# Gate and up blocks of five experts as pairs of seven quarter products, with weight differences on GpSimd and VectorE

## What was changed

Two 128-wide blocks, gate and up of the same 128 hidden units, are a matrix of 1024 x 256; with the expert's tokens cut into two halves they are made as a 2x2 by 2x2 product with seven products in place of eight (the Strassen-Winograd form). Each of the seven has four weight tiles and half of the expert's tokens. This holds for all 11 pairs of the experts of rank 1 to 4 and for pairs 4 to 10 of rank 0, in the first pass. For each pair GpSimd makes two differences of weights (t1 and, in place, b12), VectorE the two others (t2, t4), each of 128x512, for the next pair while the present one is multiplied; ScalarE copies four partial results out of PSUM, VectorE adds three parts and makes two products with the SiLU where it made one. VectorE makes the four sums of inputs of an expert during the down blocks of the one before. These experts' weights are loaded in strips of 64 columns. GpSimd's gathers come one behind each pair's differences, and the results of the expert before leave PSUM in four parts rather than two.

```diff
+    direct = [4] + [0] * (EXPERTS - 1)
+    quick = [(r, j) for r in range(turned_ranks) for j in range(direct[r], KE)]
+    half = lambda r: CAPS[r] // 2
+    differences = lambda n: (t_others[n % 3], t_two, t_others[(n - 1) % 3])
+    banks_of = lambda n, r: [ps[:, bank, 0:half(r)] for bank in ((0, 1, 2), (2, 1, 0))[n % 2]]
...
@@ GpSimd
+                for n in range(len(quick)):
+                    combine(n)
+                    if n + 1 < GATHERS:
+                        fetch(n + 1)
...
+            def combine(n):
...
+                wait_weights(pool, r, j)
+                if n >= 2:
+                    pool.wait_ge(products, product_no(n - 2, P4))
+                give(pool, nc.gpsimd.tensor_tensor(t1, b12, b11, ALU.subtract), combined, combined_no(n, T1))
+                give(pool, nc.gpsimd.tensor_tensor(b12, b22, b12, ALU.subtract), combined, combined_no(n, T3))
@@ TensorE
-                    m.strip = 64 if cap < P else P
+                    m.strip = 64 if cap < P or first_pass(p) and 0 < r < turned_ranks else P
...
+            def pair(r, j):
+                m.strip = 64
...
+                if n:
+                    pe.wait_ge(made_by_dve, made_no[n - 1, "c11"])
+                multiply(m, r1, HK, b11, a11).then_inc(products, 1)
...
+                if n:
+                    pe.wait_ge(made_by_dve, made_no[n - 1, "c21"])
+                pe.wait_ge(combined, combined_no(n, T3))
+                multiply(m, r2, HK, b12, s3).then_inc(products, 1)
...
+                pe.wait_ge(made_by_dve, made_no[n, "t2"])
+                pe.wait_ge(partials, partial_no(n, OF_1))
+                multiply(m, r1, HK, t2, s2, onto=True).then_inc(products, 1)
+                pe.wait_ge(m.evac, base + 2 * j)
+                multiply(m, r3, HK, b21, a12).then_inc(products, 1)
+                pe.wait_ge(partials, partial_no(n, OF_16))
+                multiply(m, r1, HK, t1, s1, onto=True).then_inc(products, 1)
+                pe.wait_ge(made_by_dve, made_no[n, "t4"])
+                multiply(m, r2, HK, t4, a22, onto=True).then_inc(products, 1)
...
+                pe.wait_ge(partials, partial_no(n, OF_165))
+                multiply(m, r1, HK, b22, s4, onto=True).then_inc(m.blocks_done, 2)
@@ ScalarE
+                    take(of_1, r1, OF_1, P1, "c11")
+                    take(of_7, r2, OF_7, P7, "c22")
+                    take(of_16, r1, OF_16, P6, "c21")
+                    if r and 2 <= j < 6:
+                        take_result_part(r - 1, j - 2)
+                    act.wait_ge(m.evac, base + 2 * j)
+                    take(of_165, r1, OF_165, P5)
+                    act.wait_ge(made_by_dve, made_no[n, "c21"])
+                    nc.scalar.activation(silu_t[j % 2][:, 0:CAPS[r]], gated[:, 0:CAPS[r]], ACT.Silu).then_inc(silu, 1)
@@ VectorE
+            def combine(n, which):
...
+                if which == "t2":
+                    dve.wait_ge(combined, combined_no(n, T1))
+                    if n:
+                        dve.wait_ge(products, product_no(n - 1, P6))
+                    give(dve, nc.vector.tensor_tensor(t2, b22, t1, ALU.subtract), made_by_dve, made_no[n, "t2"])
+                else:
+                    if n:
+                        dve.wait_ge(products, product_no(n - 1, P5))
+                    give(dve, nc.vector.tensor_tensor(t4, b21, t2, ALU.subtract), made_by_dve, made_no[n, "t4"])
+
+            def add_parts(r, j):
...
+                if ahead:
+                    combine(n + 1, "t2")
+                dve.wait_ge(products, product_no(n, P2))
+                dve.wait_ge(partials, partial_no(n, OF_1))
+                made(r3, of_1, gated[:, 0:h], "c11")
+                if ahead:
+                    combine(n + 1, "t4")
+                dve.wait_ge(partials, partial_no(n, OF_165))
+                made(of_165, of_7, of_165, "c22")
+                dve.wait_ge(products, product_no(n, P4))
+                made(r2, of_16, gated[:, h:cap], "c21")
+                dve.wait_ge(silu, r * KE + j + 1)
+                nc.vector.tensor_tensor(hid[:, j, h:cap], silu_t[j % 2][:, h:cap], of_165, ALU.mult).then_inc(m.evac, 1)
+                dve.wait_ge(m.blocks_done, base + 2 * j + 2)
+                nc.vector.tensor_tensor(hid[:, j, 0:h], silu_t[j % 2][:, 0:h], r1, ALU.mult).then_inc(m.evac, 1)
```

More of the change, by code:

```diff
@@ L2855, in stage_moe @@
     rows_of = lambda r: out_rows[r % 2][0].rearrange("p a c -> p (a c)")
-    silu_t = [W[:, 16 + i, 0:CAP] for i in range(2)]
+    flat_w = W[:].rearrange("p a c -> p (a c)")
+    late_w = 16 * S
+    silu_t = [flat_w[:, late_w + i * CAP:late_w + (i + 1) * CAP] for i in range(2)]
     out_rows = [(m.HN[:, 4 * i:4 * i + 2, :], m.HN[:, 4 * i + 2:4 * i + 4, :]) for i in range(2)]
@@ L2881, in stage_moe @@
     other_slots = flat[:, after + 2 * S:after + 2 * S + P]
+    direct = [4] + [0] * (EXPERTS - 1)
+    quick = [(r, j) for r in range(turned_ranks) for j in range(direct[r], KE)]
+    number = {pair: n for n, pair in enumerate(quick)}
+    half = lambda r: CAPS[r] // 2
+    by_tile = lambda t, r: t.rearrange("p (k c) -> p k c", c=half(r))
+    s_room = HK * (CAP // 2)
+    s_at = [(flat, after + 2 * S + P + i * s_room) for i in range(3)] + [(flat_w, late_w + 2 * CAP)]
+    sums_of = lambda r: [by_tile(t[:, at:at + HK * half(r)], r) for t, at in s_at]
@@ new lines, in stage_moe @@
+    gated = flat[:, after + 2 * S + P + 3 * s_room:after + 2 * S + P + 3 * s_room + CAP]
+    sgb = m.sgb[:].rearrange("p a c -> p (a c)")
+    part_at = [(sgb, 0), (sgb, CAP // 2), (flat_w, late_w + 2 * CAP + s_room), (flat_w, late_w + 2 * CAP + s_room + CAP // 2)]
+    parts_of = lambda r: [t[:, at:at + half(r)] for t, at in part_at]
+    four = lambda t: t.rearrange("p (k c) -> p k c", c=P)
+    t_two, t_others = four(m.spare[:, 0, :]), (four(m.spare[:, 1, :]), m.sgw[:],
+                                               four(m.pw[:].rearrange("p a c -> p (a c)")))
@@ new lines, in stage_moe @@
+    differences = lambda n: (t_others[n % 3], t_two, t_others[(n - 1) % 3])
+    banks_of = lambda n, r: [ps[:, bank, 0:half(r)] for bank in ((0, 1, 2), (2, 1, 0))[n % 2]]
+    past = dict(m.past)
+    products, partials, combined, inputs, made_by_dve = m.products, m.partials, m.combined, m.inputs, m.added
+    product_no = lambda n, i: past["products"] + 6 * n + i
+    OF_1, OF_7, OF_16, OF_165 = range(1, 5)
+    partial_no = lambda n, i: past["partials"] + 4 * n + i
+    combined_no = lambda n, i: past["combined"] + 2 * n + i
@@ new lines, in stage_moe, with quarters @@
+    inputs_no = lambda r, i: past["inputs"] + 4 * r + i
+    dve_order = []
+    for n, (r, j) in enumerate(quick):
+        ahead = (r, j + 1) in number
+        dve_order += [(n, "t2"), (n, "t4")] if j == direct[r] else []
+        dve_order += [(n + 1, "t2")] if ahead else []
+        dve_order += [(n, "c11")]
+        dve_order += [(n + 1, "t4")] if ahead else []
+        dve_order += [(n, "c22"), (n, "c21")]
+    made_no = {name: past["added"] + i + 1 for i, name in enumerate(dve_order)}
+    def quarters(j):
+        g, u = (four(m.ring[:, (2 * j + i) % SLOTS, 0:D]) for i in range(2))
+        return g[:, 0:HK, :], u[:, 0:HK, :], g[:, HK:, :], u[:, HK:, :]
@@ L2882, in stage_moe, with wait_weights @@
+    def wait_weights(eng, r, j):
+        for b in (2 * j, 2 * j + 1):
+            s = b % SLOTS
+            eng.wait_ge(m.loaded[s], 16 * (uses[s] + r * used[s] + b // SLOTS + 1))
     of_choice, moved, in_range = m.small[:, 3 * ST:5 * ST], m.small[:, 48:48 + 2 * ST], m.small[:, 28:28 + 2 * ST]
@@ L2945, in body, with fetch @@
                 pool.sem_inc(order, 1)
-                for i in range(first_pass(p), GATHERS):
+                def fetch(i):
                     if i > BUFS or not first_pass(p) and i == BUFS:
@@ L2954, in body @@
                 if not first_pass(p):
+                    for i in range(GATHERS):
+                        fetch(i)
                     return
+                for n in range(len(quick)):
+                    combine(n)
+                    if n + 1 < GATHERS:
+                        fetch(n + 1)
                 pool.wait_ge(turned, GATHERS - 1)
@@ L2963, in body @@
                     final.add(m, pool, k)
+            def combine(n):
+                r, j = quick[n]
+                b11, b12, b21, b22 = quarters(j)
+                t1, t2, t4 = differences(n)
+                wait_weights(pool, r, j)
[3 more added lines that the diff above has]
+                give(pool, nc.gpsimd.tensor_tensor(b12, b22, b12, ALU.subtract), combined, combined_no(n, T3))
             def gather(table, at):
@@ L3086, in body @@
                             turn_result(r - 1)
+                        if first_pass(p) and (r, b // 2) in number:
+                            if b % 2 == 0:
+                                pair(r, b // 2)
+                            continue
                         if closing and b >= up:
@@ L3204, in take_result, with take_result_part, store_result @@
```

(63 more changed lines are left out.)

18 lines of the change are left out of this document (added).

## What the kernel has to compute

```python
def swiglu(t, wg, wu, wd):
    return (jax.nn.silu(t @ wg) * (t @ wu)) @ wd

def moe_swiglu(h, router_w, wg, wu, wd):
    t = h.reshape(bsz * s, d)
    logits = (t @ router_w).astype(jnp.float32)
    top_logits, top_idx = lax.top_k(logits, TOP_K)
    top_w = jax.nn.softmax(top_logits, axis=-1)
    gates = jnp.einsum('tk,tke->te', top_w, jax.nn.one_hot(top_idx, N_EXPERTS, dtype=jnp.float32)).astype(h.dtype)
    y = jnp.zeros_like(t)
    for e in range(N_EXPERTS):
        y = y + gates[:, e:e + 1] * swiglu(t, wg[e], wu[e], wd[e])
    return y.reshape(bsz, s, d)
```

## Baseline

| what | value |
|---|---|
| time, median of 3 runs | 1955.49 us (1955.22 to 1956.7) |
| the profiled execution's own time | 1949.73 us |
| its span in the profile | 1947.8 us |
| mean granted TensorE clock | 0.992 |
| TensorE busy, whole span | 1904.4 us (98%) |
| VectorE, ScalarE, GpSimd busy, whole span | 869.9, 567.6, 681.8 us |
| 1362 to 1800 us (experts of rank 0 to 4 and the start of rank 5): TensorE busy | 438.0 of 438 us |
| the same stretch: VectorE, ScalarE, GpSimd busy | 30.5, 71.5, 17.3 us |
| the same stretch: moved by DMA, by part | 227 to 298 GB/s |

### Profiler output for the unedited kernel

How to read it: one execution, slowest core, us unless ns; L and a number is a source line. 1 busy time by engine, 2 the same in 40 slices (tenths; PEclk the granted TensorE clock), 3 DMA queues, 4 the chain that set the end, 5 groups by cost and what they waited for, 6 DMA issues and landing times. The chain is left out here.

```text
span 1947.8 us, 35922 instructions
## 1 busy us (share of the span) xinstructions
PE 1904.4 (98%) x14694; PEld 1581.6 (81%) x14694; DVE 869.9 (45%) x1177; ACT 567.6 (29%) x1210; POOL 681.8 (35%) x590
## 2 busy tenths in 40 slices
PE   8999998999999999999999999999999999999997
PEld 7778643888747888888867888744999999999996
DVE  4898587667425444444336777632200000000023
ACT  1443213455512111110036657532120211111102
POOL 6755432655314434444527777520300000000011
PEclk9999998999999999999999999999999999999999
DMA  9214750322224666631211111101967578778893
GB/s 333 88 55 152 277 187 27 104 86 66 82 67 156 214 212 216 212 124 60 103 65 67 67 67 67 56 12 47 309 214 254 192 248 269 254 262 336 335 347 151
DMA packets 82820, 313.53 MB, mean 161 GB/s; under 512 B 10121, under 2 KB 10641, under 8 KB 82529
## 3 DMA queue, kind: packets, MB, share of 16 engines
q1 hardware_dynamic: 75952, 289.73, 42.3%
q0 software_dynamic: 4464, 14.35, 2.1%
q10 hardware_dynamic: 2241, 7.14, 1.0%
HBM read 301.43 MB, written 9.75 MB: 160 GB/s over the span
## 5 line engine op out<-in xcount | busy, mean ns | idle before, releaser
L259 PE MATMUL banks<-sb_act,sb_ring 128*64 128x112 f32 (+10 forms) x5184 | 685.7, 318 | 1.7 <-DMA sb_ring<-in_w_moe_up 1.0
L259 PEld LDWEIGHTS banks<-sb_act,sb_ring 128*128 128x128 f32 (+1 forms) x5184 | 598.7, 173 | 79.8 <-issue 66.6
L259 PE MATMUL banks<-sb_x_norm,sb_ring 128*128 128x256 f32 (+3 forms) x1616 | 332.5, 405 | 1.5 <-ACT sb_ring L460 1.5
L259 PEld LDWEIGHTS banks<-sb_x_norm,sb_ring 128*128 128x128 f32 (+1 forms) x1616 | 243.0, 171 | 65.2 <-issue 29.7
L3436 DVE TENSOR_TENSOR sb_act<-sb_work,banks 128x192 f32<-128x192 f32 (+7 forms) x88 | 27.1, 308 | 485.3 <-PE banks L259 478.2
L435 POOL TENSOR_TENSOR sb_ring<-sb_ring 128x512 f32<-128x512 f32 x146 | 207.1, 1419 | 101.6 <-PE banks L259 53.4
L259 PE MATMUL banks<-sb_work,sb_ring 128*128 128x256 f32 (+2 forms) x1028 | 223.4, 413 | 9.3 <-DMA sb_ring<-in_w_kv 7.5
L259 PEld LDWEIGHTS banks<-sb_work,sb_ring 128*128 128x128 f32 (+1 forms) x1028 | 149.8, 170 | 61.2 <-issue 40.0
L2969 POOL DMA_INDIRECT sb_work<-first_expert_rows,sb_table x8 | 7.5, 937 | 441.5 <-DMA first_expert_rows<-sb_x_norm 439.4
L3238 ACT ACTIVATE sb_work<-banks 128x192 f32<-128x192 f32 (+7 forms) x88 | 25.8, 294 | 295.9 <-PE banks L259 293.9
L491 POOL TENSOR_TENSOR sb_act<-sb_act,sb_ring 128x256 f32<-128x256 f32 x75 | 72.3, 964 | 70.1 <-ACT sb_act L460 62.7
(11 more groups left out here) (499 smaller groups left out, 2427.2 us busy)
## 6 DMA issues: line engine op xcount, KB each, us to landing
sb_ring<-in_w_moe_up SPq DMA_DIRECT2D x176, 512.0 KB, 4.8
sb_ring<-in_w_moe_down SPq DMA_DIRECT2D x64, 704.0 KB, 6.2
sb_act<-in_cond_w SPq DMA_DIRECT2D x84, 512.0 KB, 4.0
sb_ring<-in_w_ffn_up SPq DMA_DIRECT2D x44, 512.0 KB, 5.3
sb_ring<-in_w_h_in SPq DMA_DIRECT2D x32, 512.0 KB, 4.2
sb_ring<-in_w_in SPq DMA_DIRECT2D x28, 512.0 KB, 6.5
sb_ring<-in_w_m_in SPq DMA_DIRECT2D x24, 512.0 KB, 4.0
sb_ring<-in_w_ffn_down SPq DMA_DIRECT2D x16, 704.0 KB, 5.5
```

The lines of the kernel that those rows point to most:

```text
L259: last = m.nc.tensor.matmul(out[part], weights[:, part], act, start=start, stop=stop, skip_group_check=skip)
```

## Expected

TensorE bounded the old stretch; a new round through three engines would take 3.9 to 4.1 us a pair. Gains of 3.5, 5, 3.5 and 1 us (ranks 0 to 3), less 3 (rank 4), gave 10: 1945.5 us, range 1934 to 1958.

## Measured

New time over old: 1.0143, so slower.

| what | before | after |
|---|---|---|
| time, median of 4 runs | 1956.1 us (1955.22 to 1960.34) | 1981.19 us (1976.99 to 1987.45) |
| ratio to the kernel before | | 1.0143, 95% interval 1.0118 to 1.0169 |
| span of the profiled execution | 1947.8 us | 1979.8 us |
| TensorE, VectorE, ScalarE, GpSimd busy | 1904.4, 869.9, 567.6, 681.8 us | 1906.6, 1046.5, 614.5, 816.1 us |

What follows compares the result with a forecast made beforehand.

Steps and rivals of the forecast that it cites:

- The way in which it was said it might end slower: VectorE and GpSimd hold each other up: rounds 4.5 us, ranks 2 to 4 lose 14, time 1960 us; slower had 0.18.
- the price of VectorE's small operations: In a pair's round through three engines, each small VectorE operation was put at about 0.25 us.
- the sum of the round: Round of a pair through TensorE, VectorE and ScalarE: 1.6 + 0.75 + 0.6 + 0.5 + 0.4, about 3.9 to 4.1 us.
- GpSimd slowing VectorE's large operations: GpSimd's two differences, 2.6 to 2.8 us, slow VectorE's beside them; a 128x512 VectorE operation takes 0.7 to 0.97 us.
- The first term: If TensorE stayed the bound: 3.9 us from 7 pairs of rank 0, 19.6 from the 44 others, 23.5 in all.
- rank 0 gains in its pairs: Rank 0, seven pairs at 192 tokens: keeps 3.5 us of gain.
- rank 4 loses most: Rank 4's pairs: a loss of about 3 us, the only rank forecast to lose.
- weights do not run short: Weight stream has to rise to about 310 GB/s at most, which later experts show without stalls.

## Looking back

### Why the prediction was wrong

- The time was forecast at 1945.5 us and faster, in a range of 1934 to 1958; it is 1981.19, slower by 1.4% (ratio 1.0143, 1.0118 to 1.0169). The way in which it was said it might end slower, VectorE and GpSimd holding each other up, is the one that came, with rounds of 4.7 to 5.3 us rather than the 4.5 given for it.
- **The main cause is one small add on VectorE, c22, that GpSimd holds up in 33 of the 44 pairs of ranks 1 to 4.** It has 80 elements a partition in rank 2 and both inputs in SBUF; there it takes 1.27 us, from 0.11 us after the start of GpSimd's 128x512 difference to 0.10 us after its end, where it takes 0.24 us alone. c21, the SiLU and TensorE's second product stand behind it; TensorE waited 23.8 us for c21 between 1370 and 1762 us, and for nothing in that part of the kernel before. A pair takes 5.29, 5.00, 4.90 and 4.73 us in ranks 1 to 4, and was 5.01, 4.37, 4.15 and 3.72 as two plain blocks. With GpSimd's differences cut to 8 elements a partition TensorE never waits for VectorE, and an undisturbed pair takes 4.51, 4.15, 4.03 and 3.80 us. With GpSimd at full work, but one operand of c22 in PSUM, it also takes 4.51, 4.15 and 4.03 in ranks 1 to 3. The difference is 0.78 + 0.85 + 0.87 + 0.93 = 3.4 us for one pair of each rank, and some eight pairs of each pay it: about 27 us, an estimate. Taking the hold away alone gave only 10 us back (ratio 1.0091, and 1.0093 with the operand in PSUM), because TensorE's instructions, the last cause below, came late in its place.
- The step that failed is the price of VectorE's small operations in the sum of the round, "each small one about 0.25": c22 took 1.18 to 1.36 us in the pairs where it was held. The sum of the round was right in its other terms: of the 128x512 operations on VectorE t4 takes 0.69 us and t2 0.80 to 0.84 in the mean, ScalarE's 0.24 to 0.36, GpSimd's 1.27. The prediction allowed for GpSimd slowing VectorE's large operations (0.7 to 0.97 us) and took the small ones from a row whose second input is in PSUM. A hold is not in proportion to the held operation; it lasts until the other engine's instruction ends. The Trainium skill has the rule in "SBUF — State Buffer", section "Who interferes with whom": a VectorE instruction with two SBUF inputs contends with a GpSimd instruction that reads SBUF, one with at most one SBUF input, outside VectorE's 2-port modes, does not. Both halves agree with the traces here, 1.27 us with two inputs in SBUF and 0.24 with one in PSUM, in the same place of the program.
- Neither of two other orders took the hold away. With c21 ahead of c22 the pairs stayed within 0.04 us in ranks 1 to 4, the wait moved to the fourth product, and the kernel took 1.0178 times the time before. With GpSimd's start moved behind c22, t2 was held instead (from 1560 to 1660 us 1.10 to 1.41 in the mean and not 0.69), pairs took 4.55 to 4.64 us, and the kernel took 1.0103 times. Per pair, GpSimd reads SBUF for 2.55 us and VectorE's four operations from SBUF alone take 0.69 + 0.69 + 0.24 + 0.24 = 1.86; taking turns, they would fill 4.4 us, more than TensorE's 3.80 to 4.15 in ranks 2 to 4. That sum is an estimate and somewhat high: with c22 out of it, it is 4.17 us, and with c22's operand in PSUM rank 3 still had pairs of 4.03.
- The first term, TensorE's own gain, was too large. 44 pairs were to give 19.6 us by a fixed cost of 1.6 ns an instruction. By the undisturbed pairs they can give 11 x (0.50 + 0.22 + 0.12 - 0.08) = 8.4 us, and rank 4 nothing at all: 3.80 us a pair and not 3.35. Inside a product the forecast held: at 68 columns one instruction follows another after 30.3 ns, where it gave 29.9. The loss is at the seven hand-overs from product to product, 0.08 us a pair at 96 columns, 0.29 at 80 and 0.41 at 68. A part of it is ScalarE's: at 80 columns and fewer the fifth and the seventh product start 0.05 us after its copy ahead of them ends, so the shorter products wait for these copies; what delays the third stays open.
- One cause was not in the prediction at all: TensorE's instructions come late. With c22's hold taken away the kernel was still 1.0091 times the time before, though its undisturbed pairs are faster than the plain blocks of before in ranks 0 to 3. What took its place are short waits of TensorE inside products: 17.8 us of its weight loads' time, 9.6 in the changed kernel and 0.2 before. A pair is 112 matrix products and as many weight loads where it was 32 of each. In the trace the long ones of these waits (0.5 us or more, 13 of them) all stand at multiples of 256 instructions, and each ends 1.23 to 1.59 us after a 16 KB packet of TensorE's instruction queue has landed. The waits at such places are 15.4 of the 17.8 us, 5.8 of the 9.6 in the changed kernel, and none before. With the gate and up weights' loads cut to an eighth of their bytes, and not one TensorE instruction changed, they fell from 15.4 to 5.0 us and the ratio to 0.9992, so the weight stream has a part in it. With a strip width of 128 and half the instructions they were gone, but a floor of another kind came in (6.25 us a pair); with fewer instructions in the down blocks alone the ratio fell to 1.0055, in an interval that overlaps the one of 1.0091. In the Trainium skill, "Runtime: NRT & Kernel Launch", section "Instruction fetch mechanics", instructions come in blocks of 16 KiB, 256 instructions, over the engine's own DMA queue. The trace agrees: 119 packets and 1.95 MB before, 158 and 2.59 MB after, 16.4 KB a packet. The page has the cost of passing from block to block mostly hidden; that was so in the kernel before and not at the density of the pairs, and the measurement decides.
- Right were: that rank 0 gains in its pairs (4.68 us and not 5.21), that rank 4 loses most (9.1 us), that weights do not run short (TensorE's wait for them behind rank 4 is 0.7 us, 1.0 before, and there is none within the five ranks). Rank 0 lost its gain again at the start: its first two pairs waited for GpSimd and VectorE, once for 2.95 us, and the three products behind that took 1.2 to 1.3 us each instead of 0.66. The granted clock was 0.50 there (1.2 and not 2.4 GHz) for 3.4 us, from 1402.3 to 1405.7, right behind the wait of 2.95 us; that is 1.7 us lost, an estimate.

The causes can't be added up simply, because one hides the other: while VectorE holds TensorE, late instructions have time to arrive. Taking c22's hold away brought 10 us of its 27, and the waits for late instructions rose from 5.8 to 15.4 and 19.8 us in the two runs that did so. No run had GpSimd at full work, c22 free and the weight stream small at once.

### What to carry to other kernels

When work is shared between VectorE and GpSimd, list VectorE's operations with two inputs in SBUF, however small, and charge each with the whole GpSimd instruction that it can meet, or keep one of its inputs in PSUM; then add up both engines' time from SBUF and hold it against the round. A seven-product form pays while a product is long: here pairs on 192 and 184 tokens still gained 0.5 us of 5, those on 136 lost with every hold removed. And after a bottleneck is taken away by experiment, read the waits again before calling it the only one.

### What the runs showed of the hardware

- TensorE in float32 with weights 128 columns wide takes 112 ns an instruction at 96, 92, 80, 76 and 68 moving columns alike; in strips of 64 columns the same products ran at 30 to 41 ns an instruction, four for what two did. Narrow strips are faster below some 130 columns: an estimate from 48.3 ns at 112 columns and 51.5 at 120 in the kernel before, of which four reach 224 ns there. "TensorE: Matmul & The Clock Gate" in the Trainium skill, section "LDWEIGHTS (loading the stationary operand)", gives a weight load's time in nanoseconds as its columns divided by 1.2. By that rule 128 columns take 107 ns (an estimate), and the trace, with 112, is near it; 64 columns would take 53 ns, where this trace has 30 ns from one instruction to the next at 68 moving columns, and the measurement decides.
- A block of TensorE's instructions can be late: its packet took 0.95 us, and TensorE went on 1.2 to 1.6 us after it had landed. In the kernel before, the packets started at least 201 instructions ahead of need, in the kernels with the pairs some started with fewer than 50 left.
- Behind waits of 2.4 and 2.95 us the granted clock of TensorE fell to 0.50 for 3.4 us, once in the run with the small differences and once in the changed kernel.
- Between a small VectorE add with two inputs in SBUF and a GpSimd 128x512 subtraction, who starts first decides: in rank 0 the add started 0 to 3 ns ahead and took 0.26 us, and GpSimd's took 1.39 to 1.40 and not 1.27; in rank 1 it started 25 to 28 ns behind and took 1.35.
- A VectorE instruction that started half a microsecond ahead of GpSimd's was not safe from it, in one place. The timeline of the changed kernel in rank 0, VectorE and GpSimd:

```profile
1398.13 2.36 DVE L3484 TENSOR_TENSOR sb_spare<-sb_ring,sb_spare 128x512 f32<-128x512 f32 x1
...
1398.66 1.28 POOL L3025 TENSOR_TENSOR sb_pw<-sb_ring 128x512 f32<-128x512 f32 x1
1400.01 1.60 POOL L3026 TENSOR_TENSOR sb_ring<-sb_ring 128x512 f32<-128x512 f32 x1
```

t4 takes 0.69 us alone. It began 0.53 us before GpSimd's difference and ended 0.55 us after it, and GpSimd's next one took 0.33 us longer than alone. GpSimd's time spans are rough, and it issued an indirect DMA just before, so who held whom first stays open here.
